# A two-layer hybrid encoder on eight cores: q of the next pair projected ahead of v and u of the current one

**Trace summary.** How to read it: one execution, slowest core, us unless ns; L and a number is a source line. 1 busy time by engine, 2 the same in 40 slices (tenths; PEclk the granted TensorE clock), 3 DMA queues, 4 the chain that set the end, 5 groups by cost and what they waited for, 6 DMA issues and landing times.

```text
span 638.5 us, 13722 instructions; the slowest of 8 cores (626.0 to 638.5 us)
## 1 busy us (share of the span) xinstructions
PE 568.5 (89%) x4343; PEld 316.0 (49%) x4343; DVE 369.2 (58%) x799; ACT 341.9 (54%) x698; POOL 126.1 (20%) x162
## 2 busy tenths in 40 slices
PE   0148989997999999999989798879999999999996
PEld 0145544453555555555545444445555555555553
DVE  1226554655665757566567528267575757575656
ACT  2144764354756565465666355645656565656550
POOL 6024120022022212021231403002020202021210
PEclk9999999997999999999999999999999999999999
DMA  8999999289928985857999995967271727252403
GB/s 144 209 200 206 172 167 204 58 184 196 192 67 170 184 180 121 175 116 190 169 186 200 141 194 90 192 145 177 62 181 56 176 60 177 60 141 59 100 34 117
DMA packets 122518, 93.35 MB, mean 146 GB/s; under 512 B 100176, under 2 KB 108752, under 8 KB 121424
## 3 DMA queue, kind: packets, MB, share of 16 engines
q1 hardware_dynamic: 108656, 60.49, 42.1%
q0 software_dynamic: 13792, 31.98, 31.4%
HBM read 79.35 MB, written 17.83 MB: 152 GB/s over the span
## 4 chain that ended last, share of the span: by engine, by line
PE 65%; DMA 10%; SPq 6%; DVE 6%; issue 5%; ACT 5%; POOL 1%; DVEq 0%; ACTq 0%; POOLq 0%
PE ps L451 35%; PE ps L550 7%; PE ps L556 7%; DMA sb_spare<-ada 5%; PE ps L520 5%; SPq L1606 3%; DMA sb_xres<-x 3%; PE ps L539 3%; SPq L1627 2%; DMA sb_xres<-xin 2%; PE ps L422 2%; PE ps L439 2%; DVE ps L1194 1%; ACT sb_xr L774 1%; PE ps L481 1%
## 5 line engine op out<-in xcount | busy, mean ns | idle before, releaser
L451 PE MATMUL ps<-sb_WA,sb_hT 128*128 128x512 bf16 x1232 | 289.3, 380 | 3.8 <-DVE sb_xres L1197 1.2
L451 PEld LDWEIGHTS ps<-sb_WA,sb_hT 128*128 128x128 bf16 x1232 | 117.4, 98 | 125.2 <-issue 10.3
L864 ACT ACTIVATE sb_PT<-ps 128x512 bf16<-128x512 f32 x204 | 117.4, 593 | 45.7 <-PE ps L520 44.4
L1499 POOL TENSOR_TENSOR sb_wgt<-sb_sg,sb_rinv 128x512 f32<-128x512 bf16 x34 | 36.2, 1064 | 367.1 <-DVE sb_rinv L1172 358.8
L520 PE MATMUL ps<-sb_Qz,sb_Kz 128*128 128x256 bf16 x408 | 75.5, 273 | 8.4 <-DMA sb_Qz<-sb_qx 4.3
L550 PE MATMUL ps<-sb_Wout,sb_yT 128*128 128x512 bf16 x272 | 70.6, 382 | 4.4 <-DVE sb_vn L1101 2.9
L1194 DVE TENSOR_TENSOR ps<-ps,sb_gate_bc 128x512 f32<-128x512 f32 x68 | 47.2, 694 | 41.2 <-PE ps L556 41.1
L556 PE MATMUL ps<-sb_Wout,sb_yT 128*128 128x512 bf16 x272 | 70.5, 383 | 0.0
L1484 POOL COPY sb_Kz<-sb_Kn 64x1536 bf16<-64x1536 bf16 (+1 forms) x40 | 55.9, 1397 | 47.7 <-DVE sb_Kn L1072 44.8
L1058 DVE TENSOR_SCALAR sb_hT<-sb_hT,sb_Gc,sb_adacol 128x256 bf16<-128x256 bf16 (+1 forms) x136 | 44.4, 404 | 21.6 <-DMA sb_hT<-sb_xr 21.2
L830 ACT ACTIVATE sb_vsq<-ps 128x512 bf16<-128x512 f32 x34 | 20.2, 594 | 57.9 <-PE ps L451 57.9
(11 more groups left out here) (119 smaller groups left out, 605.3 us busy)
## 6 DMA issues: line engine op xcount, KB each, us to landing
x<-sb_xres SPq DMA_DIRECT2D x18, 512.0 KB, 5.0
sb_xres<-x SPq DMA_DIRECT2D x17, 512.0 KB, 5.2
out<-sb_xres SPq DMA_DIRECT2D x16, 512.0 KB, 3.0
sb_WB<-ada POOLq DMA_DIRECT2D x12, 512.0 KB, 10.6
sb_xres<-xin SPq DMA_DIRECT2D x12, 512.0 KB, 5.7
sb_Wout<-w_out POOLq DMA_DIRECT2D x4, 1024.0 KB, 38.8
sb_xres<-xin POOLq DMA_DIRECT2D x6, 512.0 KB, 51.2
sb_Wout<-ada POOLq DMA_DIRECT2D x4, 512.0 KB, 26.4
```

Source lines behind the costliest of these rows:

```text
L451: m = nc.tensor.matmul(o[:], lhsT=H[:, kc, i * 128:(i + 1) * 128], rhs=W[:, kc, :], start=(kc == 0), stop=(kc == 7))
L864: nc.scalar.activation(out=PT[kv * 3 + r][:], in_=ps[3 + t % 2][:], func=AF.Exp).then_inc(s_pt, 1)
L1499: nc.gpsimd.tensor_tensor(out=wgt[:, i].rearrange("p (a e) -> p a e", e=64), in0=sg[p.g % 2][:, i].rearrange("p (a e) -> p a e", e=64), in ...
```

**Timings so far.**

- time, median of 3 runs: 636.78 us (635.11 to 640.22)
- time of the profiled execution: 639.5 us
- span of its slowest core, core 5: 638.5 us
- spans of the eight cores: 626.0 to 638.5 us
- TensorE matmul busy: 568.5 us (89%)
- VectorE busy: 369.2 us (58%)
- ScalarE busy: 341.9 us (54%)
- GpSimd busy: 126.1 us (20%)
- TensorE idle in 0 to 40 us: 33.4 us
- TensorE idle in 150 to 300 us: 1.7 us
- TensorE idle in 300 to 450 us: 14.5 us
- TensorE idle in 450 to 600 us: 1.1 us

**Task.**

```python
ada = cond @ w_ada[l] + b_ada[l]
shift, scale, gate = jnp.split(ada, 3, axis=-1)
h = _rms(x) * norm_gain[l]
h = h * (1.0 + scale[:, None, :]) + shift[:, None, :]
proj = h @ w_in[l]                                   # 1024 -> 2816
q, k, v, g_attn, u, v_gm, g_gm = jnp.split(proj, splits, axis=-1)
attn = _windowed_gqa(q, k, v, q_gain[l], k_gain[l], sink[l])   # q and k normed; +-128 tokens; 8 heads, 2 kv heads
gm = _chunked_gmlp(u, v_gm, w_s[l], b_s[l])          # u * (W_s RMS(v_gm) + b_s), chunks of 128 tokens
y = jnp.concatenate([attn * jax.nn.silu(g_attn), gm * jax.nn.silu(g_gm)], axis=-1)
x = x + gate[:, None, :] * (y @ w_out[l])
```

**Patch.** In each step TensorE projects q of the next pair's first block ahead of v and u of the current pair's first block. The three take banks `bC`, `bD`, `bA` where they took `bA`, `bC`, `bD`. ScalarE's square and scale of that q, and VectorE's reduce and norm, go ahead of those of v. The second part of layer 1's adaLN (g = 3 and g = 5) follows the first with only one q projection between them. For g = 2 and g = 7 the norm of x takes one common place: the square of both blocks, after a prob of the second block, in one call; the scale after v's; the VectorE part after the adaLN columns.

```diff
@@ TensorE, step
             score(a, 0, 1, 1)
-            vg(a, 0, bC)
+            qp(b, 0, bC)
             score(a, 0, 1, 2)
-            up(a, 0, bD)
+            vg(a, 0, bD)
             weigh(a, 0, 0)
-            qp(b, 0, bA)
+            up(a, 0, bA)
             k_proj(kvs[0], bB)
...
             qp(b, 1, bB)
+            ada1(g, 1, bA)
             weigh(a, 1, 0)
             score(a, 1, 1, 2)
             gmlp(a, 1, bC)
-            ada1(g, 1, bA)
@@ ScalarE, step
-            mid, late = g == 2, g == 7
+            late = g in (2, 7)
...
             prob(a, 0, 1, 1)
-            v_square(a, 0, bC)
+            q_square(b, 0, bC)
             prob(a, 0, 1, 2)
+            q_scale(b, 0)
+            v_square(a, 0, bD)
             v_scale(a, 0)
-            if mid:
-                square(units[norms[-1]], 0)
-            q_square(b, 0, bA)
             k_square(kvs[0], bB)
-            q_scale(b, 0)
             prob(a, 1, 0, 0)
             k_scale(kvs[0], bB)
             prob(a, 1, 0, 1)
-            if mid:
-                square(units[norms[-1]], 1)
-                scale(units[norms[-1]])
+            if late:
+                square(units[norms[-1]])
             v_square(a, 1, bC)
             prob(a, 1, 0, 2)
             v_scale(a, 1)
...
             if late:
-                square(units[norms[-1]], 0)
+                scale(units[norms[-1]])
             prob(a, 1, 1, 0)
-            if late:
-                square(units[norms[-1]], 1)
-                scale(units[norms[-1]])
@@ VectorE, step
+            q_reduce(b, 0)
+            q_norm(b, 0, bC)
             v_reduce(a, 0)
-            v_norm(a, 0, bC)
-            gated_u(a, 0, bD)
             denominator(a, 0, 0)
-            q_reduce(b, 0)
+            v_norm(a, 0, bD)
+            gated_u(a, 0, bA)
             denominator(a, 0, 1)
             invert(a, 0)
-            q_norm(b, 0, bA)
             k_place(kvs[0], bB)
...
             v_place(kvs[0], bB)
-            if mid:
-                normed(units[norms[-1]])
             v_reduce(a, 1)
...
             ada1(g, 0, bA)
-            denominator(a, 1, 0)
+            ada1(g, 1, bA)
             if late:
                 normed(units[norms[-1]])
+            denominator(a, 1, 0)
             q_reduce(b, 1)
-            ada1(g, 1, bA)
```

More of the change, by code:

```diff
@@ L882, in step @@
             prob(a, 0, 1, 0)
-            if norms and not mid and not late:
+            if norms and not late:
                 square(units[norms[-1]])
```

**Outcome.** New time over old: 0.9859, so faster.

The changed kernel takes 629.0 us (median of 4 runs, 628.78 to 629.25) against 638.5 us for the kernel before (median of 4 runs, the three known before the prediction, with their median of 636.78, among them); the ratio is 0.9859 with a 95% interval of 0.9818 to 0.9899. It is faster by 1.4%, or 9.5 us. The profiled execution is one of 628.79 us. Its slowest core is core 7 with 627.8 us; the eight cores span 616.2 to 627.8 us, on the mean 622.0 where they were 631.3.

A forecast was written before the change was run, and what follows sets the result against it. The prediction took the kernel as bound by TensorE where the change acts; 3.56 + 0.49 + 2.2 = 6.3 us at g = 2, less about 1.3 us taken back, gave 5 us, or 631.8 us, range 626.5 to 638.5.

The forecast's parts named there:

- the pause at g = 2: Step g = 2: ScalarE idles 6.48 us for x, holding the squares of q and k; TensorE waits 3.56 us for k's.
- The sum: Step g = 2, core 5: 3.56 us and 0.49 us of waits plus 2.2 us for the clock, 6.3 us off the path.
- the clock's share: After the pause at g = 2: half of 4.49 us TensorE work at granted clock 0.50, estimated at 2.2 us.
- 1.3 us come back at the change of layers: Change of layers, where x and weights come by DMA: part of the pause can return, about 1.3 us taken back.
- q projected ahead gives nothing by itself: Plain steps: the 1.89 us of q projection moved ahead of v and u are not removed and give nothing by themselves.
- No cost from v: Plain step, v's norm before the gMLP matmuls: v projected 1.9 us later leaves 1.0 us of room, no wait expected.
- The strongest way to the other side: Plain steps: q's 1.4 us of VectorE go ahead of v's; v last by 0.7 us in 15 steps, 10.5 us; 642 us.

**Why the prediction was right, and where it wasn't.**

The prediction was 631.8 us (626.5 to 638.5), about 0.8% faster; measured were 629.0 us, 1.4% faster. The side and the range were right, and the main cause was the one named. The time was 2.8 us too long and the gain about half of the measured one, 5 us against 9.5; the difference is larger than 2.8 us because the kernel before, with its fourth run, stands at 638.5 us and not at 636.8. What came, faster by over 1%, had been given 0.33, less than the 0.59 for within 1%.

**The main cause, the pause at g = 2: right.** The prediction said that ScalarE came to the square of x before x had landed, sat idle 6.48 us, and held the squares of q and k, for which TensorE waited. In short, the main cause of the shorter time is a call of ScalarE that waited 3.8 to 6.6 us for x at g = 2, by core, and no longer stands ahead of work that TensorE needs: step 2 gives 4.80 of the 9.3 us by which the cores got shorter on the mean. This is shown. With one square moved behind k's in the kernel before, on ScalarE alone, the kernel took 634.6 us against 638.4 and the step 32.93 us against 36.94. With one square put back early into the changed kernel, somewhat further ahead than it had stood, the step took 38.41 us against 32.14, and the kernel's time ratio to the one before went from 0.9859 to 0.9953, which is 6.0 us. ScalarE works through its list in program order; a call that waits stops all behind it, whether their data is there or not. By the Trainium skill, "TensorE: Matmul & The Clock Gate", section "Architectural detail", ScalarE's and VectorE's queues are strictly first in, first out. The trace agrees: in the kernel before, the square of q ran at 148.02 us, right after that of x, though q's matmuls had been done since 142.3 us, 5.7 us earlier:

```profile
140.38 1.89 PE L451 MATMUL ps<-sb_WA,sb_hT 128*128 128x512 bf16 x8
...
148.02 0.58 ACT L846 ACTIVATE sb_qsq<-ps 128x512 bf16<-128x512 f32 x1
```

**Its size: right for the core it was read from.** The sum was 3.56 us of waiting, 0.49 us more for q's norm and 2.2 us for the clock, 6.3 us in all. Core 5's step 2 went from 37.8 to 31.2 us, 6.6 us. Step 2 of core 5, before and after (the step's length, TensorE's busy time, then the other engines'; the granted clock is the third number from the end):

```profile
129.23:167.07 37.84, 33.79 (x228) 17.80 (x227) 20.11 (x42) 19.32 (x39) 7.38 (x10) 0.91 1.01 198
...
128.76:159.97 31.21, 31.15 (x228) 17.02 (x227) 18.62 (x40) 19.41 (x39) 7.28 (x10) 1.00 1.10 216
```

TensorE's idle time fell from 4.05 us, the two waits of the sum, to 0.06, and its 228 matmuls took 31.15 us instead of 33.79: the clock's share, estimated at 2.2 us, was 2.6. The mean over the cores is 4.80 us, 2.8 of idle time and 2.0 of the clock, as the cores waited between 0.9 and 3.7 us for k's square and four of them still wait for a prob behind the second block of x. That this mean lies near the predicted 5 us for the kernel is luck, since those 5 us hold the 1.3 us taken back. By the Trainium skill, "TensorE: Matmul & The Clock Gate", section "What's actually happening", the gate gives either half or the full rate, 1.2 or 2.4 GHz. The trace agrees: the 0.50 of core 5 from 148 to 154 us is the lower level for the whole stretch; means such as 0.72 are a mixture of the two.

**"1.3 us come back at the change of layers": wrong, this is the step that failed.** The prediction took 1.3 us off its sum, since part of a pause can return where x and weights come by DMA. Nothing came back; steps 7 to 10 got 3.4 us shorter on the mean (138.84 to 135.41 us) and core 5's from 144.7 to 130.4 us. Two causes are seen. At g = 7 the norm of x stood ahead of a prob of the second block, for which a score of TensorE waited. The timeline of before, core 5:

```profile
328.43 0.38 PE L520 MATMUL ps<-sb_Qz,sb_Kz 128*128 128x256 bf16 x2 [1.46 <-ACT sb_PT L864]
```

With the norm's place changed alone the step fell from 32.93 to 31.82 us, with the order of q, v and u changed alone it stayed at 32.94. In the changed kernel it takes 31.4 us on five cores, but TensorE waits 1.0 to 2.3 us for a prob on the other three, and on one of them the step takes 35.5 us, so the mean is 32.29. In steps 8 to 10 the order takes away the wait for v's norm, 1.83 us on the mean, and most of one for a bank that VectorE's add frees, 1.06 us, and brings a new one for the modulated x, `hT`, of 2.21 us. The wait for the transposed q fell too, from 1.32 to 0.28 us, but with the norm's place alone it was 0.21 us, so it can't be put down to the order. With the order alone these steps took 103.83 us against 105.91. But the cores scatter by 10 us there, and with the old order put back from g = 7 on the time ratio was 0.9872, with an interval that holds the 0.9859 of the change, so this last share isn't shown in the time.

**"q projected ahead gives nothing by itself": right for plain steps, wrong as a whole.** Steps 11 to 15 are equal to 0.01 us. Yet the order alone made the kernel 0.9912 of before. In step 2 it let ScalarE do q's square and scale ahead of the square of x, so that q's norm came free of the pause and the pause itself got shorter; the step fell by 2.85 us. For that reason the parts do not add up: 0.9924 for the norm's place alone, 0.9912 for the order alone, 0.9859 for everything.

**Left out of the sum: the adaLN part.** In the kernel before, step 5's second adaLN part came last in TensorE's list, and the gate matmuls of the next step, in the same bank, waited for VectorE to drain it. The timeline of before, core 5:

```profile
259.80 1.91 PE L398 MATMUL ps<-sb_WB,sb_xh 128*128 128x256 bf16 x16
...
261.88 0.69 DVE L1214 TENSOR_TENSOR sb_gate_bc<-ps,sb_gate_bc 128x512 f32<-128x512 f32 x1 [1.40 <-PE ps L398]
...
262.72 1.89 PE L451 MATMUL ps<-sb_WA,sb_hT 128*128 128x512 bf16 x8 [0.80 <-DVE sb_gate_bc L1214]
```

Moved ahead of the weighted sum and the gMLP, the drain is over in time: step 5 takes 33.87 us against 34.83, on every core alike. It is 34.83 with the norm's place alone and with the order alone, so by elimination it is this part; it wasn't run by itself.

**No cost from v: right.** The prediction saw 1.0 us of room between v's norm and the gMLP; it is 0.8 us, and TensorE waits for v's norm nowhere from 115 us on, on any core. The strongest way to the other side, v last by 0.7 us in 15 steps and 642 us, did not come about. Its sum doesn't hold by its own numbers either, as q's 1.4 us less the 1.0 us of room leave 0.4 us and not 0.7, 6 us in 15 steps and about 638 us. What the run shows: in the plain step of the changed kernel VectorE sits idle for 0.73 us ahead of v's norm, waiting for ScalarE's scale, so q's 1.4 us on VectorE are not what v's norm ends last by.

**What to carry to other kernels.**

On an engine that runs its list in order, put a call that may wait for a load behind everything whose data is on chip and for which TensorE will wait; one square moved behind the squares of q and k and two probs was worth 4 of the 37 us of its step. Look for such a place in the rows as an idle time released by a DMA, followed at once by calls whose input had been ready long before. And when a producer is pulled forward, check what it reads as well as what reads it: q projected earlier made TensorE wait for the transposed and modulated x, 2.2 us on the mean, once at the change of layers, where two transposes took 11.9 us together on core 7.

**What the runs showed of the hardware.**

A short wait of TensorE can cost more than itself. In the kernel before, core 2 waited 1.6 us for k's square at g = 2, core 6 waited 0.9 us, and both then waited 1.2 us for q's norm. The waits of core 2 and then of core 6, and the windows of both from 148 to 154 us, in the same order:

```profile
PE ps L430 <- ACT sb_ksq L816: 1.6, 1, 1.6
PE ps L550 <- DVE sb_qx L1131: 1.2, 1, 1.2
```

```profile
PE ps L550 <- DVE sb_qx L1131: 1.2, 1, 1.2
PE ps L430 <- ACT sb_ksq L816: 0.9, 1, 0.9
```

```profile
core 2: us, PE busy (x) PEld busy (x) DVE busy (x) ACT busy (x) POOL busy (x), PEclk, DMA share, GB/s
...
148.00:154.00 6.00, 5.29 (x29) 2.91 (x31) 5.08 (x11) 2.81 (x8) 3.77 (x5) 0.72 1.05 218
...
core 6: us, PE busy (x) PEld busy (x) DVE busy (x) ACT busy (x) POOL busy (x), PEclk, DMA share, GB/s
...
148.00:154.00 6.00, 6.00 (x44) 3.49 (x43) 5.79 (x13) 2.59 (x6) 3.23 (x4) 1.00 0.87 191
```

Core 2's granted clock fell to a mean of 0.72 and its step took 35.8 us; core 6 kept 1.00 and took 33.9 us. The difference of the two waits is 0.7 us, that of the steps 1.9 us; TensorE's busy time in the step, for nearly the same matmuls, is 32.6 us on core 2 and 31.5 on core 6, so about 1.1 us of the difference is the clock.
